# Gate projections of a hybrid attention and scan layer: one stage later, tanh from PSUM

**Profile.** One profiled execution on the slowest core, in us unless ns is written; L12 is line 12 of the kernel. 1 busy time (PEld: TensorE's weight loads), 2 busy tenths in 40 slices (PEclk: granted clock), 3 DMA queues, 4 the chain that ended last, 5 costly groups with the idle time before them and its releaser, 6 DMA issues.

```text
span 4020.7 us, 76966 instructions; the slowest of 8 cores (3990.4 to 4020.7 us)
## 1 busy us (share of the span) xinstructions
PE 2760.6 (69%) x23516; PEld 1979.1 (49%) x23516; DVE 2309.2 (57%) x5530; ACT 1818.9 (45%) x4623; POOL 365.1 (9%) x641
## 2 busy tenths in 40 slices
PE   3565677777777777768686868686868687645313
PEld 2353464646464646545555646555555565523313
DVE  5273565757575757555757575757575666412343
ACT  3351546454545555454545454545464645412200
POOL 1000000000000000001000101010101000025200
PEclk8887899999899999989898989898999898875556
DMA  8777344443435352526262626262626253498556
GB/s 165 167 193 196 132 160 153 160 158 138 180 132 186 131 182 98 209 80 240 73 234 77 241 77 229 79 230 88 223 86 221 86 192 121 138 219 110 83 171 209
DMA packets 217829, 628.13 MB, mean 156 GB/s; under 512 B 58340, under 2 KB 137188, under 8 KB 155144
## 3 DMA queue, kind: packets, MB, share of 16 engines
q0 software_dynamic: 117376, 523.56, 41.4%
q1 hardware_dynamic: 100056, 99.64, 8.0%
HBM read 598.44 MB, written 71.44 MB: 167 GB/s over the span
## 4 chain that ended last, share of the span: by engine, by line
PE 32%; DMA 25%; DVE 16%; issue 16%; ACT 8%; POOL 1%; DVEq 1%; ACTq 0%; SPq 0%; POOLq 0%
PE bank L546 13%; DMA wbuf<-wbf 10%; DMA wbf<-wbuf 5%; PE bank L754 4%; PE bank L764 3%; PE bank L593 3%; DMA sss<-gT 3%; DVE acc L1197 2%; DVE yt L1305 2%; DVE yt L1310 2%; DMA zs<-sssmT 2%; DVE ogf L1251 1%; PE bank L689 1%; DVE t L1207 1%; DMA sss<-qT 1%
## 5 line engine op out<-in xcount | busy, mean ns | idle before, releaser
L546 PE MATMUL bank<-hT,wbuf 128*128 128x256 bf16 (+2 forms) x8160 | 1086.1, 285 | 194.2 <-DVE t L1207 81.8
L546 PEld LDWEIGHTS bank<-hT,wbuf 128*128 128x128 bf16 x8160 | 800.8, 103 | 388.0 <-issue 242.0
L1197 DVE SCALAR_TENSOR_TENSOR acc<-bank,prm_sb,acc 128x256 f32<-128x256 f32 x1152 | 549.1, 482 | 214.6 <-ACT acc L885 127.5
L1441 POOL DMA_DIRECT2D wbuf<-wbf x432 | 228.4, 529 | 3278.5 <-PE bank L546 2620.4
L885 ACT ACTIVATE acc<-bank,prm_sb 128x256 f32<-128x256 f32 x384 | 176.3, 468 | 479.3 <-PE bank L546 479.2
L754 PE MATMUL bank<-ynT,wbuf 128*128 128x256 bf16 (+1 forms) x2176 | 276.3, 285 | 81.7 <-DMA wbuf<-wbf 63.2
L593 PE MATMUL bank<-wbuf,hT 128*128 128x512 bf16 x1056 | 265.0, 403 | 90.1 <-DMA wbuf<-wbf 64.4
L901 ACT ACTIVATE xbcT<-acc,prm_sb 128x256 bf16<-128x256 f32 (+1 forms) x408 | 202.4, 500 | 189.7 <-DVE acc L1197 188.8
L754 PEld LDWEIGHTS bank<-ynT,wbuf 128*128 128x128 bf16 x2176 | 216.4, 103 | 125.6 <-issue 89.3
L1032 ACT ACTIVATE gT<-bank 128x256 bf16<-128x256 f32 (+1 forms) x272 | 100.6, 375 | 322.6 <-DMA sss<-gT 192.0
L1001 ACT ACTIVATE Eb<-bank 128x512 bf16<-128x512 f32 x264 | 152.8, 598 | 180.6 <-PE bank L692 178.7
(11 more groups left out here) (238 smaller groups left out, 5513.1 us busy)
## 6 DMA issues: line engine op xcount, KB each, us to landing
wbuf<-wbf POOLq DMA_DIRECT2D x432, 1024.0 KB, 6.9
xin<-xp SPq DMA_DIRECT2D x64, 512.0 KB, 12.0
wbuf<-wall POOLq DMA_DIRECT2D x27, 1024.0 KB, 9.9
wbf<-wbuf POOLq DMA_DIRECT2D x27, 1024.0 KB, 11.7
yp<-sttr SPq DMA_DIRECT2D x64, 256.0 KB
gT<-sssm SPq DMA_DIRECT2D x22, 512.0 KB, 4.6
sss<-gT SPq DMA_DIRECT2D x22, 512.0 KB, 5.4
qT<-sssm SPq DMA_DIRECT2D x10, 512.0 KB, 4.5
```

Source lines behind the costliest of these rows:

```text
L546: i = T.matmul(bk[:, 0:n], lhsT=wbuf[ws][:, kc, cj * 128:(cj + 1) * 128], rhs=src[:, kc, 0:n], start=(kc == 0), stop=(kc == 7))
L1197: V.scalar_tensor_tensor(out=a, in0=src, scalar=w, in1=a, op0=ALU.mult, op1=ALU.add).then_inc(s_taps, 1)
L1441: G.dma_start(out=wbuf[w][:], in_=wbf[g] if t else wall[g]).then_inc(ld_w[w], 16)
```

**Old kernel.**

| | before |
|---|---|
| median of 3 runs | 4019.06 us (4014.83 to 4031.68) |
| profiled execution | 4021.74 us, span 4020.7 us |
| spans of the 8 cores | 3990.4 to 4020.7 us |
| TensorE busy | 2760.6 us (69%) |
| VectorE busy | 2309.2 us (57%) |
| ScalarE busy | 1818.9 us (45%) |
| mean granted TensorE clock | 0.858 to 0.863 |
| gate evictions (L1032) | x272, 100.6 us, 375 ns each |
| weight groups loaded from bf16 copies | x432, 1024 KB, 6.9 us to landing |

**Computes.**

```python
h = rms_norm(x, p['norm_w'])
q, k, v, z_a, z_s, xbc, dt_raw, g = split(h @ w_in)      # 1024 x 9760
o_a = window_attention(rope(q), rope(k), v) ; o_s = ssd_scan(silu(causal_conv(xbc)), dt) ...
p_a = (o_a * silu(z_a)) @ w_attn_proj                     # 1024 x 1024
p_s = rms_norm(o_s * silu(z_s)) @ w_ssd_proj              # 2048 x 1024
g_a, g_s = split(g)                                       # 2 x 1024: the branch gates
y = x + (sigmoid(g_a) * p_a + sigmoid(g_s) * p_s) @ w_out
```

**Modification.** The gate projections of tile t are taken out of its scan stage and put ahead of its tail, which stands in the convolution stage of tile t + 1. The copy to `gT` becomes a tanh straight from PSUM, the step `gtanh` and its semaphore go, and VectorE waits for the eviction of the column block that it reads. In the sample tile the gates stay where they were.

```diff
-        out += spread(x[4:], tail_turns(t - 1) if t else [])
+        out += spread(x[4:], gate_turns(t - 1) + tail_turns(t - 1) if t else [])
         if t != SMP:
             scan = ssd_turns(t)
-            gates = gate_turns(t)
-            norms = spread_turns(rms_turns(t + 1), gates[0:4])
-            f = z_turns(t) + qk_turns(t) + spread_turns(attn_turns(t), norms + gates[4:8]) + spread_turns(vdt_turns(t + 1), gates[8:16])
+            f = z_turns(t) + qk_turns(t) + spread_turns(attn_turns(t), rms_turns(t + 1)) + vdt_turns(t + 1)
             out += spread(f, scan)
-            out.append(('gtanh', t, 0))
...
-            gates = gate_turns(t) + [[('gtanh', t, 0)]]
+            gates = gate_turns(t)
...
-                    A.activation(out=gT[:, ci, 0:n], in_=bk[:, 0:n], func=AF.Copy).then_inc(free[b], 1)
-                elif k == 'gtanh':
...
-                    A.activation(out=gT[:, :, 0:n], in_=gT[:, :, 0:n], func=AF.Tanh, scale=0.5).then_inc(s_gt, 1)
+                    A.activation(out=gT[:, ci, 0:n], in_=bk[:, 0:n], func=AF.Tanh, scale=0.5).then_inc(free[b], 1)
...
                     dve.wait_ge(full[b], u)
-                    dve.wait_ge(s_gt, t + 1)
+                    _, gb, gu = bank(('gate', t, co))
+                    dve.wait_ge(free[gb], fcount[gb, gu])
...
                     dve.wait_ge(full[b], u)
+                    _, gb, gu = bank(('gate', t, 8 + co))
+                    dve.wait_ge(free[gb], fcount[gb, gu])
```

More of the change, by code:

```diff
@@ L458, in build_program @@
         s_y, s_ysq, s_rsn, s_yn = (sem(x) for x in ("s_y", "s_ysq", "s_rsn", "s_yn"))
-        s_S, s_Sb, s_Sz, s_hl, s_gt = sem("s_S"), sem("s_Sb"), sem("s_Sz"), sem("s_hl"), sem("s_gt")
+        s_S, s_Sb, s_Sz, s_hl = sem("s_S"), sem("s_Sb"), sem("s_Sz"), sem("s_hl")
         s_m, s_ps, s_yadd = sem("s_m"), sem("s_ps"), sem("s_yadd")
```

**Predicted.** TensorE was taken to set the pace where the change acts. Per tile, +12 us in the convolution stage against 9 to 10 back in the scan stage gave net +2.5, some +40 over 16 tiles: 4060 us, range 3980 to 4130.

**After the run.** The edit cost 7.2% of the run time.

The changed kernel takes 4307.53 us (median of 10 runs, 4303.11 to 4360.63) against 4025.36 us of the kernel before (median of 10, 4014.83 to 4095.62): a ratio of 1.0721, 95% interval 1.0684 to 1.0759, so 7.2% slower. In some executions of every kernel the cores of one die run at a lower granted clock and the time is some per cent longer; ratios and intervals are taken over the others. The forecast was 4060 us, with 4130 as its upper end. The profiled execution took 4304.07 us, its cores 4281.6 to 4303.0 us, at mean granted clocks of 0.821 to 0.834 (before 0.858 to 0.863).

The account below looks back on a forecast made before the run.

Parts of the forecast that it names:

- four more weight groups in a stage that already waits for them cost about one more wait, +3 us: Convolution stage, per tile: the gates' four weight groups of 1 MB add about one more wait of TensorE, +3 us.
- gates that fall into the waits for the taps: Convolution stage: about 3 us of the 14.7 us of projections fall into TensorE's waits while VectorE works on the taps.
- the tanh over the whole tile that holds up the first convolution evictions: Stage boundary: ScalarE loses table load and long tanh, 1.28 + 3.62 us; about 3 us of hold-up reaching TensorE goes.
- The 14.7 us of gate matmuls in the convolution stage: Sixteen gate projections per tile move from the scan stage to the convolution stage, adding 14.7 us of TensorE work there.
- The row of 5.53 us: Profile row read as six gate projections taking 5.53 us, from which sixteen per tile were put at 14.7 us.
- The scan stage, said to give back 9 to 10 of 14.7 us: Scan stage: gates fill TensorE's waits for VectorE and ScalarE there, so only 9 to 10 of 14.7 us come back.
- 12 were predicted: Convolution stage, per tile: projections, waits for taps, ScalarE hold-up and one more weight wait together make +12 us.
- that silu and tanh share a table: ScalarE: the sixteen small tanh replace copies of the same size and share the silu's table.
- 16 equal tiles: Whole kernel: net +2.5 us for each of 16 tiles, some +40 us.

**Why the prediction was wrong.**

The main cause of the outcome: moving the four gate weight groups into the convolution stage made TensorE wait longer for weights, 17.2 us per tile instead of 10.6 over tiles 2 to 15 (in the convolution stage alone 17.2 instead of 8.1), and its matmuls ran at up to half speed behind the waits. With a fifth weight buffer in both kernels the loss of 7.2% shrank to 2.7%; with the four loads left out, 7.2% became 2.6%.

Direction. The prediction said slower (chance 0.52) and named 4060 us, +40; measured were 4307.53 us, +282. The direction held and so did the kind of cause, late weights in the convolution stage; the size was off by a factor of seven and the time lay outside the range of 3980 to 4130.

The step that failed: "four more weight groups in a stage that already waits for them cost about one more wait, +3 us". In its place stand, in one tile of each kernel compared, 9.8 us more waiting in the convolution stage (16.7 against 6.9) and about 3.5 us more for slow matmuls behind the waits, some 8 us per tile against 4.5, by the difference of each slow group to the same group at full speed (3.57 against 1.89 us for eight matmuls of 512 columns). That is +13 us where 3 were set. The stall was in view beforehand: GpSimd issued the loads in pairs after 8 to 15 us of waiting for the last matmul of an `xbc` group (kernel before, core 3):

```profile
2242.53 1.07 POOL L1441 DMA_DIRECT2D wbuf<-wbf  x2 [8.45 <-PE bank L546]
...
2258.45 1.07 POOL L1441 DMA_DIRECT2D wbuf<-wbf  x2 [13.65 <-PE bank L546]
...
2275.18 1.07 POOL L1441 DMA_DIRECT2D wbuf<-wbf  x2 [14.46 <-PE bank L546]
```

What counts is the lead: TensorE's work between the end of the group that holds a buffer and the first use of the group that takes it over. An estimate from the list of steps, with 0.9 us for a block of 256 columns and 1.8 us for each `ps`, `wo` or `zs` step as the traces show them, gives the new order five places per tile with a lead below the 7.1 us that a load takes from issue to landing: 2.6, 3.5, 5.3, 3.5 and 1.8 us, 19 us short in all. The old order has three that count, 2.6, 2.6 and 5.2 us, 11 us short. Measured were 17.2 and 10.6 us of waiting. The same count gives 3 us short for the changed kernel with five buffers (measured 2.5), none for the kernel before with five (0.1), and 11 us for the changed kernel without the gate loads (10.1).

A second term failed too. The prediction took off about 3 us for gates that fall into the waits for the taps, and another 3 us for the tanh over the whole tile that holds up the first convolution evictions. TensorE's waits for VectorE's taps were 3.0 us before, all in the first blocks behind the late evictions, and almost none after (2.7 us in twelve tiles). It has no other wait at that border, so both terms are the same 3 us, taken off twice.

The 14.7 us of gate matmuls in the convolution stage: held. In the steady stretches one convolution block and two gate or `pa` blocks take 2.65 us, of which the convolution block has 0.90, so sixteen gates take 14 us. The row of 5.53 us that the prediction read as six gate blocks held, by the evictions behind it, one gate block and five convolution blocks; their price is nearly the same.

The scan stage, said to give back 9 to 10 of 14.7 us: it became 14.4 us shorter by the evictions. About 3 us of that only belong to the border, since the first `acc` eviction stood nearly 6 us behind the start of its matmuls as long as the tanh of 3.62 us was ahead of it, and 2 us after; another 2.6 us are a wait for weights that the new order has no longer there. That leaves some 9 us for the gates themselves, close to what was predicted, and no part of the loss. The same border shift stands in the 29 us by which the convolution stage grew; without it the stage grew by about 26 us, where 12 were predicted: 14 us of gates and 13 us for late weights, less 3 us of waits for the taps, plus 1.9 us of a wait for VectorE (`qT`) ahead of `wo` that the waits for weights had covered.

The tanh: that silu and tanh share a table held, with one load for both per tile (1.28 us) before and after. With the gates moved but a single tanh kept behind the sixteenth, the kernel took 4297.85 us, against 4307.53: the sixteen small ones cost and gain nothing measurable.

The sum took 16 equal tiles. Tile 1 alone lost far more: its convolution stage went from 108.8 to 164.7 us. There the weights come from the f32 originals and are copied back to memory from the same buffers, and a buffer comes free only after the copy: TensorE waited 75.6 us for weights in it instead of 43.3. The sample tile's convolution stage, which has the gates and the tail of the last prompt tile, went from 66.9 to 102.5 us.

Open: with five buffers in both kernels the changed one still takes 2.7% more. Per tile 2.5 us of the 4.4 are waits for weights and 2.6 us slower matmuls. The convolution stage of tile 1 takes 149.2 us there against 107.2. What lowers the clock is not shown. ScalarE also loads its tables more often, 132 times against 100 on core 3, with four buffers as with five, mostly two more per tile in the scan stage at 1.28 us each; what that costs TensorE no run separates.

**What to carry to other kernels.**

With buffers handed out in turn, go through the order of first and last use before moving work: a load starts when the work that holds its buffer ends, and the lead it gets is the work between that end and its own first use. A block that stays open while all the other buffers are in use too leaves no room to load ahead, whatever the mean DMA rate says; in a convolution stage of the changed kernel the DMA engines were 53% busy at 199 GB/s, and TensorE waited 17.2 us per tile. The Trainium skill, Perfetto Trace Analysis, section Optimization Strategy, says that a gap which repeats on the engine that should be saturated can mean too little room for the next tile, buffer count among the reasons. Here the same gaps stood in every tile, and one buffer more took 4.0% off the kernel before and 8.1% off the changed one (0.9856 / 1.0721).

**What the runs showed of the hardware.**

A wait of 3 to 6 us mostly costs more than itself: behind waits of 3.08 and 6.36 us the matmuls took 1.86 and 3.57 us instead of 1.04 and 1.89, at a granted clock of 0.54 and 0.50, which is the lower level of 1.2 GHz. The window of the second (changed kernel, core 3):

```profile
2237.40:2241.00 3.60, 3.56 (x10) 1.39 (x11) 0.00 (x0) 0.00 (x0) 0.00 (x0) 0.50 0.97 374
```

It is not so behind every one. In the kernel before a wait of 3.33 us was followed by sixteen matmuls of 256 columns in 1.91 us, full speed:

```profile
3278.03 1.91 PE L754 MATMUL bank<-ynT,wbuf 128*128 128x256 bf16 x16 [3.33 <-DMA wbuf<-wbf]
```

With the fifth buffer the convolution stage of the changed kernel ran at a granted clock of 0.99, with TensorE busy 65.2 of 68.0 us. From 2195 to 2225 us of their spans all eight cores showed 1.00, with TensorE busy 27.2 to 30.0 of 30 us. The scan stage showed a lower clock wherever the gates had left it, with or without stalls ahead of it: medians over tiles 2 to 15 of 0.84 in the changed kernel and 0.85 to 0.86 with five buffers, against 0.90 and 0.91 in the kernel before with four and five. A single tile misleads here: the changed kernel has 0.83 to 0.88 over these tiles and with five buffers 0.82 to 0.88, and the windows shown above, 0.89 and 0.82, stand near the two ends.

DMA reached up to 436 GB/s in the bursts of weight loads, against a mean of 199 GB/s over the stage: the mean did not show that loads were late.
